# The z projection of the SSD mixer moved from a block ahead of the scan into the slots of the scan

### What does this kernel compute?

```python
z, xbc, dtf, dtb = ...                      # columns of h @ w_in; z is (tokens, 1024)
xbc = jax.nn.silu(_dwconv_grid(xbc, conv_w, conv_b, rows))
xs, bm, cm = jnp.split(xbc, ...)
y_f, ss_f = _ssd_scan(xs, dt_f, a_f, bm, cm, ssd_h0[:, 0])
y_b, ss_b = _ssd_scan(flip(xs), flip(dt_b), a_b, flip(bm), flip(cm), ssd_h0[:, 1])
y = y_f + flip(y_b) + xs * d_skip[:, None]
y = _rmsnorm(y.reshape(b, l, SSD_INNER) * jax.nn.silu(z), ssd_norm_w)
out = jnp.concatenate([o, y], axis=-1) @ w_out
```

### Which lines change?

The 8 matmuls of z for a chunk leave the block and go between the slots of the scan, right behind the multiplications by x: all 8 in slot 0 for the first chunk, and 4 and 4 in two slots for each later chunk, one chunk each 4 slots in group 0 and each 3 slots in group 1. They use a fixed PSUM bank (6), so the scan's output banks rotate over two instead of three. ScalarE no longer computes Silu of z but Tanh of z/2; VectorE then computes (tanh + 1) * z, which is twice the silu, from the tanh in SBUF and z in PSUM. The factor of two is taken out in the norm: the mean square is scaled by 0.25 and the norm's weight by 0.5. Two weight loads are issued at another place of GpSimd's program.

```diff
+            def z_first(self, g, n):
+                return max(0, (4 if g == 0 else 3) * n - 1)
+
+            def z_done(self, g, ui):
+                return [n for n in range(self.NCK) if self.z_first(g, n) + (2 if n else 1) == ui]
...
-                e.wait_ge(*slots.landed(("Z", w, g)))
-                sZ = slots.of(("Z", w, g), 8, 512)
                 for c in range(NCK):
-                    bz = begin("bz", w, g, c)
-                    acc(bz, [(hT[:, k, M.chunk(c)], sZ[:, k, :]) for k in range(8)]).then_inc(*inc("f_bz", w, g, c))
...
+                def project_z(ui):
+                    for n in range(NCK):
+                        part = ui - M.z_first(g, n)
+                        if n == 0 and part == 0:
+                            e.wait_ge(*slots.landed(("Z", w, g)))
+                            ks = range(8)
+                        elif n > 0 and part in (0, 1):
+                            ks = range(4 * part, 4 * part + 4)
+                        else:
+                            continue
+                        if ks[0] == 0:
+                            ahead[1] = begin("bz", w, g, n, bank=6)
+                        for k in ks:
+                            ins = e.matmul(ahead[1], hT[:, k, M.chunk(n)], sZ[:, k, :], start=(k == 0), stop=(k == 7))
+                        if ks[-1] == 7:
+                            ins.then_inc(*inc("f_bz", w, g, n))
...
-                        yin = begin("yin", w, g, c, bank=M.yin_bank(g, c))
+                        yin = begin("yin", w, g, c, bank=4 + c % 2)
...
                     ins.then_inc(*inc("f_scr", w, g, u))
+                    project_z(ui)
...
-                    e.wait_ge(*at("f_bz", w, g, c))
-                    e.activation(M.zs(g, c), f256(banks.of("bz", w, g, c)), AF.Silu).then_inc(*inc("zs", w, g, c))
...
+                    for c in M.z_done(g, ui):
+                        e.wait_ge(*at("f_bz", w, g, c))
+                        e.activation(M.zs(g, c), f256(banks.of("bz", w, g, c)), AF.Tanh, scale=0.5).then_inc(*inc("th", w, g, c))
...
+                def silu_z(c):
+                    e.wait_ge(*at("th", w, g, c))
+                    e.scalar_tensor_tensor(M.zs(g, c), M.zs(g, c), 1.0, f256(banks.of("bz", w, g, c)), ALU.add, ALU.mult) \
+                        .then_inc(*inc("zs", w, g, c))
...
                     for c in M.at_slot(ui, 1):
                         combine(c)
+                    for c in M.z_done(g, ui):
+                        silu_z(c)
                     for c in M.at_slot(ui, 2):
                         gated(c)
```

More of the change, by code:

```diff
@@ L487, in yT_half @@
                 return self.yT[:, :, tl * 512:(tl + 1) * 512]
-            def yin_bank(self, g, c):
-                return 4 + c % 2 if self.early(g) and c >= 4 else 4 + c % 3
+            def z_first(self, g, n):
+                return max(0, (4 if g == 0 else 3) * n - 1)
+            def z_done(self, g, ui):
+                return [n for n in range(self.NCK) if self.z_first(g, n) + (2 if n else 1) == ui]
             def at_slot(self, ui, after):
@@ L806, in ssd @@
                     ins.then_inc(*inc("f_cb", w, g, c4))
-                misc, ahead = [0], [None]
+                misc, ahead = [0], [None, None]
+                sZ = slots.of(("Z", w, g), 8, 512)
+                def project_z(ui):
[14 more added lines that the diff above has]
+                            ins.then_inc(*inc("f_bz", w, g, n))
                 def next_misc(ui):
@@ L1187, in ssd @@
                         e.wait_ge(*at("sst", w, 0))
-                        e.activation(M.sst0, M.sst0, AF.Ln, bias=EPS, scale=1.0 / 1024).then_inc(*inc("sln", w, 0))
+                        e.activation(M.sst0, M.sst0, AF.Ln, bias=EPS, scale=0.25 / 1024).then_inc(*inc("sln", w, 0))
                         e.wait_ge(*at("sln", w, 0))
@@ L1217, in act_prog @@
             e.wait_ge(*at("bcT", 1))
-            e.activation(a_bc, a_bc, AF.Exp).then_inc(*inc("aexp"))
+            e.activation(a_bc, a_bc, AF.Exp).then_inc(*inc("scT", "a"))
             e.wait_ge(*at("derived", 0))
@@ L1246, in act_prog @@
                 e.wait_ge(*at("sst", w))
-                e.activation(M.sst[:, last], M.sst[:, last], AF.Ln, bias=EPS, scale=1.0 / 1024).then_inc(*inc("sln", w))
+                e.activation(M.sst[:, last], M.sst[:, last], AF.Ln, bias=EPS, scale=0.25 / 1024).then_inc(*inc("sln", w))
                 e.wait_ge(*at("sln", w))
@@ L1666, in dve_prog @@
             e.tensor_copy(cols[:, 0:120], bk[:, 0:120])
-            e.tensor_copy(snwT, bk[:, 248:256])
+            e.tensor_scalar(snwT, bk[:, 248:256], 0.5, None, ALU.mult)
             e.tensor_copy(cols[:, 120:240], bk[:, 128:248]).then_inc(*inc("cols"))
@@ L1692, in dve_prog @@
             x_tile(2)
-            e.wait_ge(*at("aexp"))
-            e.tensor_scalar(a_bc, a_bc, -1.0, None, ALU.mult).then_inc(*inc("a_bc"))
+            e.wait_ge(*at("scT", "a"))
+            e.tensor_scalar(a_bc, a_bc, -1.0, None, ALU.mult).then_inc(*inc("dsk", "a_bc"))
             mod_add(1)
@@ L1761, in mod, with load_in @@
                 load(("mod", hb), 8, [w_mod[:, hb * 512:(hb + 1) * 512]], ("f_mod", hb))
+            def load_in(i, b):
+                wi = f_in[i]
+                load(("in", i, b), 8, [wi[:, b * 256:(b + 1) * 256], wi[:, DFF + b * 256:DFF + (b + 1) * 256]],
+                     ("f_u", i, b, 1, 2))
             def ffn(i):
[L1764 to L1767, removed]
+                wo = f_out[i]
+                for b in range(0 if i == 0 else 1, 11):
+                    load_in(i, b)
                     if mod_after_in(i, b):
@@ L1791, in ssd @@
                     weighted_x(i)
+                if M.is2d and g == 1:
+                    load_in(2, 0)
             def wout(M, part, row0, nk):
@@ L1804, in gate_weight, with load_lr @@
                 ins.then_inc(*inc("rsw", M.w, h))
+            def load_lr(w):
+                load(("lr", w), 8, [w_in[:, 3072:3104], w_in[:, 5664:5696]], ("f_dtp", w))
             for hb in range(4):
@@ L1815, in pool_prog @@
                 w, NCK, NTL = M.w, M.NCK, M.NTL
-                load(("lr", w), 8, [w_in[:, 3072:3104], w_in[:, 5664:5696]], ("f_dtp", w))
+                if w == 0:
+                    load_lr(0)
                 def ssd_loads(g):
@@ L1843, in pool_prog @@
                 wout(M, 4, 1024, 8)
+                if w == 0:
+                    load_lr(1)
                 if M.is2d:
```

### Where does the old version spend its time?

How to read it: one execution, slowest core, us unless ns; L and a number is a source line. 1 busy time by engine, 2 the same in 40 slices (tenths; PEclk the granted TensorE clock), 3 DMA queues, 4 the chain that set the end, 5 groups by cost and what they waited for, 6 DMA issues and landing times.

```text
span 1543.4 us, 26311 instructions; the slowest of 8 cores (1529.2 to 1543.4 us)
## 1 busy us (share of the span) xinstructions
PE 1362.9 (88%) x9160; PEld 717.3 (46%) x9160; DVE 646.3 (42%) x1311; ACT 630.5 (41%) x1482; POOL 205.3 (13%) x202
## 2 busy tenths in 40 slices
PE   3699999999987788779787898799779999999997
PEld 3344444444434345544444445555554444444445
DVE  2421221111256737656666433863785321111124
ACT  2811111100366636634777616765657411110014
POOL 1101111111012212301211112102101000001000
PEclk9899999999999999989999999999999999999999
DMA  9929667779086593514333351210206443333523
GB/s 238 157 29 121 90 99 110 99 94 95 1 86 89 84 156 56 78 13 59 49 49 48 55 76 35 56 29 2 28 2 83 55 54 41 44 38 38 56 47 137
DMA packets 186853, 107.17 MB, mean 69 GB/s; under 512 B 77645, under 2 KB 183398, under 8 KB 186726
## 3 DMA queue, kind: packets, MB, share of 16 engines
q0 software_dynamic: 172320, 85.24, 44.7%
q1 hardware_dynamic: 14406, 20.25, 3.9%
HBM read 180.23 MB, written 10.49 MB: 124 GB/s over the span
## 4 chain that ended last, share of the span: by engine, by line
PE 69%; DVE 9%; ACT 8%; issue 8%; DMA 5%; DVEq 1%; SPq 0%; POOL 0%; ACTq 0%; POOLq 0%
PE PS L526 60%; DVE SB L1559 2%; DMA SB<-ffn_w_in 2%; ACT SB L1159 2%; PE PS L766 2%; DMA SB<-xin 2%; PE PS L858 1%; DVE SB L1598 1%; DVE SB L1570 1%; DMA SB<-w_mod 1%; PE PS L542 1%; ACT SB L1021 1%; DVE SB L1317 1%; PE PS L605 1%; ACT SB L1061 1%
## 5 line engine op out<-in xcount | busy, mean ns | idle before, releaser
L526 PE MATMUL PS<-SB 128*128 128x512 bf16 (+4 forms) x5882 | 1086.2, 343 | 55.8 <-DMA SB<-ffn_w_in 8.8
L526 PEld LDWEIGHTS PS<-SB 128*128 128x128 bf16 (+1 forms) x5882 | 507.7, 99 | 603.2 <-issue 91.0
L1330 DVE TENSOR_TENSOR SB<-SB,PS 128x512 bf16<-128x512 f32 x132 | 90.2, 687 | 367.7 <-PE PS L526 351.7
L1051 ACT ACTIVATE SB<-PS 128x512 f32<-128x512 f32 x132 | 78.2, 597 | 364.7 <-PE PS L526 364.7
L1323 DVE SCALAR_TENSOR_TENSOR SB<-PS,SB 128x512 f32<-128x512 f32 x95 | 71.0, 750 | 198.0 <-PE PS L526 197.8
L1159 ACT ACTIVATE SB<-PS,SB 128x128 f32<-128x128 f32 x384 | 108.0, 380 | 23.3 <-DVE SB L1598 14.8
L1756 POOL DMA_DIRECT2D SB<-ffn_w_in x44 | 38.7, 885 | 447.1 <-PE PS L526 441.3
L1598 DVE TENSOR_TENSOR SB<-SB 128x512 bf16<-128x512 f32 x96 | 66.8, 703 | 23.3 <-ACT SB L1159 23.3
L1021 ACT ACTIVATE SB<-SB 128x512 bf16<-128x512 f32 x72 | 39.4, 616 | 84.3 <-DVE SB L1323 84.3
L1756 POOL DMA_DIRECT2D SB<-w_in x52 | 46.2, 896 | 192.9 <-PE PS L526 192.9
L1783 POOL TENSOR_TENSOR SB<-SB 128x512 bf16<-128x512 bf16 x44 | 48.6, 1129 | 106.8 <-DVE SB L1535 62.1
(11 more groups left out here) (167 smaller groups left out, 1200.0 us busy)
## 6 DMA issues: line engine op xcount, KB each, us to landing
SB<-ffn_w_in POOLq DMA_DIRECT2D x44, 512.0 KB, 8.3
SB<-w_mod POOLq DMA_DIRECT2D x18, 1024.0 KB, 14.9
SB<-ffn_w_out POOLq DMA_DIRECT2D x16, 704.0 KB, 7.8
SB<-w_in POOLq DMA_DIRECT2D x16, 512.0 KB, 8.4
SB<-w_in POOLq DMA_DIRECT2D x8, 1024.0 KB, 9.7
SB<-w_out POOLq DMA_DIRECT2D x8, 1024.0 KB, 10.5
SB<-xin SPq DMA_DIRECT2D x12, 512.0 KB, 20.4
SB<-w_in POOLq DMA_DIRECT2D x24, 256.0 KB, 6.3
```

The source lines that it names most:

```text
L526: ins = e.matmul(out, lhsT, rhs, start=(i == 0), stop=(i == last))
L1051: e.activation(tmp[n % 3], banks.of("g", i, b, jj, t), AF.Silu).then_inc(*inc("sgt", i, b, jj, t))
L1330: e.tensor_tensor(actT[:, 2 * b + jj, t * 512:(t + 1) * 512], tmp[n % 3], banks.of("u", i, b, jj, t), ALU.mult).then_inc(*inc("actT", i, b ...
```

### How long did it take before?

| | before |
|---|---|
| time, median of 3 runs | 1542.57 us (1540.23 to 1545.84) |
| the profiled execution, its own time | 1544.98 us |
| its span (slowest core; all cores 1529.2 to 1543.4) | 1543.4 us |
| TensorE matmul busy | 1362.9 us (88%) |
| VectorE busy | 646.3 us (42%) |
| ScalarE busy | 630.5 us (41%) |
| GpSimd busy | 205.3 us (13%) |
| chain that ended last: TensorE / VectorE / ScalarE / issue / DMA | 69% / 9% / 8% / 8% / 5% |
| block of z and x of w = 1, g = 0 | starts at 933.6 us |
| block of z and x of w = 1, g = 1 | starts at 1047.7 us |

### Faster or slower?

The edit hardly moved the run time (+0.47%).

The changed kernel takes 1549.1 us (median of 6 runs) against 1541.47 us for the kernel before in the same comparison: ratio 1.0047, 95% interval 1.0033 to 1.0061. It is slower by about 7 us. Some executions in every comparison had cores of one die at a lower clock; they are left out of the ratios.

What follows compares the result with a forecast made beforehand. It took TensorE alone to bound the blocks ahead of the scans and no engine to be full in the scans. Sum: 1542.6 - 37 saved + 17 given back = 1522 us, range 1508 to 1535 us.

Steps and rivals of the forecast that it cites:

- Which stretch TensorE alone bounds, and what is saved there: Blocks ahead of the scans: TensorE alone sets the pace; 41 us of z leave, copies show up, 37 us net saved.
- What the scans give back: Four scans: z's matmuls overflow TensorE's idle time or delay hand-overs, giving back 17 us: 7, 4 and twice 3 us.
- ScalarE's work is moved, not new.: Scans: ScalarE's work on z only changes place, so the prediction gave it no cost.
- Where z stands in TensorE's order: Sample's group 0 scan: TensorE works in order, so half of z's non-overflowing rest delays a hand-over; within that pass's 7 us.
- The table of Tanh: ScalarE in the scans: Tanh lies in another table than the exponentials around it, so table loads of 1.28 us could come.
- The feared case: Scan loop: two table loads of 1.28 us for each of 24 chunks, 62 us, time about 1568 us; slower overall 0.09.
- A load or two at most: Last scan: Ln in its middle costs a table load or two at most.
- Two output banks: Sample scans: two output banks in place of three cost at most one late start each, within the 17 us.

### Why was the prediction wrong?

The main cause of the slower kernel: the scan had idle time on every engine, but no free time. Its engines work in a ring, TensorE to ScalarE to VectorE and back, each in its program's order, and what was added to any of them lengthened the ring: left out one at a time, the matmuls, the VectorE operations and the Tanh each made the scans shorter, by 16.5, 7.5 and 12.0 us. The blocks ahead of the scans became 35.7 us shorter and the scans 37.1 us longer (226.0 to 263.1 us), and 5 us of other costs made the loss. Of these 5 us, 2.1 us stand behind the last scan and are gone when Exp takes the place of Tanh: a new table load of ScalarE and, on four of the eight cores, a lower clock behind it; the cause of 2.4 us ahead of the sample's first convolution stays open.

The prediction went step by step:

- **Which stretch TensorE alone bounds, and what is saved there.** It said that z and the transposes pace the block at 1.95 us a chunk, that 41 us of z leave, and that 4 us of copies show up: 37 us net. Measured 35.7 us. Right.
- **What the scans give back.** It said 17 us: 3, 3, 7 and 4 us. Measured 37.1 us: 8.2, 8.9, 9.5 and 10.4 us. This is the step that failed. It subtracted z's matmul time from TensorE's idle time in a window, and called half of the rest a hand-over. But in the last scan, where TensorE was idle for 20.2 us, it is idle for 20.4 us after: its busy time grew by 9.6 us and the scan, on the cores profiled, by 9.8 us. For that scan the prediction had also read the idle time of a window (1117 to 1140 us) of which two thirds lie behind the slots that take z: they are the first 22 of 32, and before the change the 23rd starts its multiplication by x at 1124.65 us. And it priced VectorE's new operation at nothing, since VectorE had idle time left. Left out alone, 148 of the 192 matmuls (32 us) took 16.5 us off the scans; the 24 operations of VectorE (16.5 us) took 7.5 us; the 24 Tanh of ScalarE (14.4 us) with their waits took 12.0 us. These add up to 36.0 us of the 37.1, though each was measured by itself, 44 matmuls were still there in the first, and TensorE's clock differed, so that the sum closes this well is not proof that the parts are independent. The cleanest reading is the first scan of the sample, where each of these kernels has cores at full clock throughout: 72.8 us before, 83.0 us after, and 5.1, 3.8 and 2.0 us less without those matmuls, the VectorE operations and the Tanh.
- **"ScalarE's work is moved, not new."** True of its amount and wrong of its price. In the block its silu was hidden behind TensorE; in the scan it stands in the ring. In the first sample scan ScalarE was idle for 13.5 us at the Tanh, waiting for z to be finished. Over the four scans these waits are 36.1 us on the core profiled. The prediction gave this term nothing, and with its waits it is a third of the growth, 12.0 of 37.1 us.
- **Where z stands in TensorE's order.** The prediction said that TensorE's order delays a hand-over, without seeing that z had been put behind the wait for VectorE's product and not ahead of it. With the same matmuls moved ahead of the wait for VectorE's product the scans took 255.9 us, 7.2 us less, 6.0 of them in group 1. In the last scan ScalarE's wait for z fell from 10.4 to 6.6 us by that move, and TensorE's for the product from 5.3 to 2.6 us. Even then 30 us of the growth stay.
- **The table of Tanh.** The feared case, two loads for each of 24 chunks, did not come: of the 24 Tanh one has a load in front, the one behind the Ln inside the last scan. "A load or two at most" for Ln in the last scan was right for that scan and short for the whole: four loads of 1.28 us are new, two of them in the last scan and one behind each mixer's last scan. With Exp in place of Tanh all four went, and the stretch behind the last scan fell from 19.5 to 17.4 us, where it was before. "ScalarE: Activation LUTs" in the Trainium skill, section "Table sets: the hidden batching unit", lists exp and tanh in one set and exp and ln in another. The trace agrees: 23 of the 24 Tanh stand among Exp without a load, and before the change the Ln did.
- **Two output banks.** It allowed at most one late start in each sample scan. With two banks alone, in the kernel before, the first scan of the sample took 1.6 us more and no other did, and that went with the clock: the core whose granted clock stayed full there took 72.8 us, as before. So the banks cost nothing that can be seen.

Even where TensorE was fullest, in the last third of the sample's first scan, its idle time did not take z in: a chunk of four slots went from 6.88 to 8.56 us (from one chunk's exponentials to the next's), by the whole 1.7 us of z, although TensorE had 3.4 us idle in 25 us there. The prediction had charged this stretch only with what overflowed that idle time and half of the rest.

The Trainium skill, "Perfetto Trace Analysis", section "Optimization Strategy", says that where the most-contended engine changes over time, performance "may be improved by interleaving those regimes". Here it was not: 35.7 us saved in one regime cost 37.1 us in the other.

### What carries over to other kernels?

Idle time inside a loop of hand-overs is not room. Before work is moved into such a loop, follow one turn of it in the timeline, and ask for each engine what the new instruction stands in front of and what it waits for; price it at a good part of its full duration, on every engine that gets a piece (here between 0.45 and 0.83 of it), and count the waits of the engine that has to consume it. If it must go in, put it ahead of a wait, not behind: here that place alone was worth 7 us of 37. And a function that replaces another to spare table loads can move the loads to the neighbours: count them over the whole program.

### What did the runs show of the hardware?

- A Tanh among Exp needed no load, and yet loads came up around Ln: before, Ln behind the scan's Exp came without a load; after, each of the three Ln has one, and so has the Tanh behind the Ln inside the last scan (4 new loads of 1.283 us each over the program).
- A load held ScalarE up for what its row says. In the changed kernel behind the last scan, with TensorE's next start below it:

```profile
1153.56 1.28 ACT L1267 ACT_TABLE_LOAD   x1 [0.34 <-DVE SB L1663]
1154.86 0.20 ACT L1267 ACTIVATE SB<-SB 128x4 f32<-128x4 f32 x1
...
1157.36 0.83 PE L529 MATMUL PS<-SB 128*128 128x128 bf16 x12 [2.59 <-DVE SB L1674]
```

The same start in the kernel before:

```profile
1155.75 0.44 PE L526 MATMUL PS<-SB 128*128 128x128 bf16 x5 [1.31 <-DVE SB L1647]
```

Ln starts 0.02 us after the load's end, and TensorE's idle time behind it grows from 1.31 to 2.59 us, by the 1.28 us of the load. "ScalarE: Activation LUTs" in the Trainium skill, section "What ACT_TABLE_LOAD costs", adds about 1.38 us of draining to the 1.28 us; these rows do not show it.

- The clock made one such load dearer on some cores. The first 3.7 us of TensorE's work behind these idle times, in the changed kernel and in the kernel before:

```profile
1157.30:1161.00 3.70, 3.65 (x45) 3.68 (x46) 2.12 (x4) 1.51 (x3) 0.00 (x0) 0.67 0.02 4
```

```profile
1155.70:1159.40 3.70, 3.65 (x65) 3.68 (x66) 2.96 (x5) 2.19 (x4) 0.00 (x0) 1.00 0.02 4
```

On this core the granted clock fell to 0.67 over that stretch (the lower level, 1.2 GHz, in a part of it), and 45 matmuls began where there were 65. The stretch from the last scan to the sums of the last norm took 17.4 us on all cores before. After, it took 18.7 us on the four cores that kept the full clock there, 1.3 us more, as the load; and 20.3 us on the four that did not. The cores of both kinds had the same 2.6 us of idle time in front.
